# Modulation products in four column groups of a bank of their own, and scores two softmax steps ahead, in a two-layer hybrid backbone

## The edit

A modulation unit becomes 256 rows of `w_mod` by 1024 result columns of one part, again 1 MB. Its eight products (two slices of rows by four groups of 256 result columns) write four column groups, 32 partitions each, of bank 7, which collects a whole part over four units; the ring of banks for all other jobs shrinks from four to three. The stationary operand is widened from 2 to 32 columns, the other 30 zero. The bias is added once for a part, over 128 partitions, with its row, bias and gain spread over partitions 0, 32, 64, 96 and 1, 33, 65, 97. The scores of step n+2 instead of n+1 are made in step n, behind the transposes instead of ahead of them; VectorE takes its maximum of step n+2 behind the copy of step n; ScalarE's exponential stays one step ahead. In the tail ScalarE does the step's exponential ahead of the tail's other parts. Small index constants are read from one table.

```diff
-MU = D // MW
+MU = KD // 2
...
-        scol = sb("scol", [P, KD, 2])
+        scol = sb("scol", [P, KD, 32])
...
+        NRING = 3
+        macc = psum[7]
...
-            if n >= 4:
-                pe.wait_ge(*emptied(*jobs[n - 4]))
-            return psum[4 + n % 4]
+            if n >= NRING:
+                pe.wait_ge(*emptied(*jobs[n - NRING]))
+            return psum[4 + n % NRING]
...
-                c0 = part * D + u * MW
-                dense_load(("mod", l, pu), wide(io["w_mod"][l, :, c0:c0 + MW]))
+                dense_load(("mod", l, pu), lambda slot: [
+                    (slot[:, 0:2 * D].rearrange("p (k n) -> p k n", k=2),
+                     io["w_mod"][l, u * 256:(u + 1) * 256, part * D:(part + 1) * D].rearrange("(p k) n -> p k n", k=2))])
...
             def mod_out(ml, part, u):
...
-                did(dve.tensor_tensor(row[:, sl], full("mod", ml, part, u)[0:2, 0:MW], row[:, sl], ALU.add),
-                    "w_dve", "mod", ml, part, u)
...
+                if u < MU - 1:
+                    return
+                row, bias_, gain, at = mod_rows(ml, part)
+                dve.wait_ge(*past(f"mbias{at}", ml, part))
+                dve.wait_ge(*past("w_full", "mod", ml, part, u))
+                did(dve.tensor_tensor(row, macc[:, 0:MW], bias_, ALU.add), "w_dve", "modp", ml, part)
...
@@ VectorE, one attention step
-                        if n + 1 < len(lst):
-                            na_max(n + 1)
+                        na_finish(n)
+                        if n + 2 < len(lst):
+                            na_max(n + 2)
                         for j, ct in mine[:1]:
                             tap(j, ct)
-                        na_finish(n)
...
@@ TensorE
             def mod_unit(ml, part, u):
-                b = take(pe, "mod", ml, part, u)
                 pe.wait_ge(*landed("mod", ml, (part, u)))
+                if u == 0 and mod_before(ml, part):
+                    pe.wait_ge(*emptied("modp", *mod_before(ml, part)))
                 w = slabs(("mod", ml, (part, u)))
-                for kk in range(KD):
-                    mm = pe.matmul(b[0:2, 0:MW], scol[:, kk, :], w[:, kk * MW:(kk + 1) * MW], start=kk == 0, stop=kk == KD - 1)
+                for k in range(2):
+                    for g in range(4):
+                        mm = pe.matmul(macc[32 * g:32 * g + 32, 0:MW], scol[:, 2 * u + k, :], w[:, k * D + g * MW:k * D + (g + 1) * MW],
+                                       start=(u, k) == (0, 0), stop=(u, k) == (MU - 1, 1))
...
@@ TensorE, one attention step
-                        if n + 1 < len(lst):
-                            scores(n + 1)
...
                         full(mm, "pt", l, h, t)
+                        if n + 2 < len(lst):
+                            scores(n + 2)
                         for ml, (part, u) in share(mod_units(l), n, len(lst)):
                             mod_unit(ml, part, u)
```

More of the change, by code:

```diff
@@ L94, in constants @@
     parts["window"] = np.where((ck >= c0) & (ck < c0 + NKW), 0.0, -1e30)
-    parts["iota4"] = np.tile(np.arange(NG), (P, 1))
-    parts["iota16"] = np.tile(np.arange(E), (P, 1))
-    parts["iotab"] = np.tile(np.arange(TAB), (P, 1))
     parts["iota64"] = np.tile(np.arange(U), (P, 1))
@@ L154, in build, with iota @@
         const = sb("const", [P, NCONST])
+        def iota(n):
+            return cst("iota64")[:, 0:n]
         def cst(name):
@@ L272, in build @@
         jobs = []
+        NRING = 3
+        macc = psum[7]
         def bank_of(key):
-            return psum[4 + known.get(("order",), {}).get(key, 0) % 4]
+            return psum[4 + known.get(("order",), {}).get(key, 0) % NRING]
         def take(pe, *key):
@@ L328, in mod_rows, with mod_before, spread @@
             at = 2 + seq.index((ml, part)) % 2
-            return rows[0:2, at, :], rows[0:2, 5 - at, :], at, 5 - at
+            return [rows[:, at, i * MW:(i + 1) * MW] for i in range(3)] + [at]
+        def mod_before(ml, part):
+            seq = [x for seq in [MOD_EARLY] + [mod_late(l) for l in range(DEPTH)] for x in seq]
+            n = seq.index((ml, part))
+            return seq[n - 1] if n else None
+        def spread(x, s_):
+            return x[s_::32, :]
         def mod_units(l):
@@ L635, in _ @@
             pool.memset(bacol[:, :, :], 0.0).then_inc(*up("fill", "bacol"))
+            pool.memset(scol[:, :, :], 0.0).then_inc(*up("fill", "scol"))
+            pool.memset(rows[:, 2:4, :], 0.0).then_inc(*up("fill", "rows"))
             pool.memset(tb[:, :], 0.0).then_inc(*up("fill", "tb"))
             def mod_load(ml, part, what):
-                row, gain, at, gain_at = mod_rows(ml, part)
-                dst, at, src = {"bias": (row, at, io["b_mod"][ml:ml + 1, part * D:(part + 1) * D]),
-                                "gain": (gain, gain_at, io["g_mix" if part == 1 else "g_ffn"][ml:ml + 1, :])}[what]
+                _, bias_, gain, at = mod_rows(ml, part)
+                dst, src = {"bias": (bias_, io["b_mod"][ml, part * D:(part + 1) * D]),
+                            "gain": (gain, io["g_mix" if part == 1 else "g_ffn"][ml, :])}[what]
                 for s_ in range(2):
-                    pool.dma_start(dst[s_:s_ + 1, :], src).then_inc(*dma(f"mrow{at}", ml, part, what))
+                    pool.dma_start(spread(dst, s_), src.rearrange("(g n) -> g n", g=4)).then_inc(*dma(f"m{what}{at}", ml, part))
             def mod_parts(seq, behind=lambda j: None, meanwhile=lambda: None):
@@ L650, in gained @@
                     return j < len(seq) and seq[j][1] in (1, 4)
+                if (0, 1) == seq[0]:
+                    pool.wait_ge(*past("fill", "rows"))
                 mod_load(*seq[0], "bias")
@@ L659, in mod_parts @@
                     pool.wait_ge(*past("modrow", ml, part))
-                    pool.dma_start(modd[ml, :, part * D:(part + 1) * D], mod_rows(ml, part)[0]).then_inc(*dma("modd", ml, part))
+                    for s_ in range(2):
+                        pool.dma_start(modd[ml, s_, part * D:(part + 1) * D].rearrange("(g n) -> g n", g=4),
+                                       spread(mod_rows(ml, part)[0], s_)).then_inc(*dma("modd", ml, part))
                     if gained(j) and j + 1 < len(seq):
@@ L896, in na_exp @@
                     did(act.activation(na_sc(b)[:, 0:kn], full("s", l, h, t)[:, 0:kn], ACT.Exp,
-                                       bias=stat[:, 16 + b:17 + b], accum_out=stat[:, 20 + b:21 + b]),
+                                       bias=stat[:, 16 + n % 4:17 + n % 4], accum_out=stat[:, 20 + n % 4:21 + n % 4]),
                         "w_act", "s", l, h, t)
@@ L942, in _ @@
                 for n_, parts in tail_steps(l):
+                    na([n_])
                     for part in parts:
                         tail(part)
-                    na([n_])
                 n = streams_out(l)
@@ L1138, in _ @@
             dve.wait_ge(*past("csilu"))
-            did(dve.tensor_copy(scol[:, :, :], full("scol")[:, 0:2 * KD].rearrange("p (k s) -> p k s", s=2)), "w_dve", "scol")
+            dve.wait_ge(*past("fill", "scol"))
+            did(dve.tensor_copy(scol[:, :, 0:2], full("scol")[:, 0:2 * KD].rearrange("p (k s) -> p k s", s=2)), "w_dve", "scol")
             def mod_out(ml, part, u):
[L1143 to L1146, removed]
-                did(dve.tensor_tensor(row[:, sl], full("mod", ml, part, u)[0:2, 0:MW], row[:, sl], ALU.add),
-                    "w_dve", "mod", ml, part, u)
[L1149 to L1155, removed]
+                if u < MU - 1:
[4 more added lines that the diff above has]
+                did(dve.tensor_tensor(row, macc[:, 0:MW], bias_, ALU.add), "w_dve", "modp", ml, part)
+                own()
+                if part in (1, 4):
+                    dve.wait_ge(*past(f"mgain{at}", ml, part))
+                    did(dve.scalar_tensor_tensor(row, row, 1.0, gain, ALU.add, ALU.mult), "modrow", ml, part)
+                else:
+                    did(dve.engine_nop(), "modrow", ml, part)
             for ml, part in MOD_EARLY:
@@ L1254, in na_max @@
                     h, t = lst[n]
-                    did(dve.tensor_reduce(stat[:, 16 + n % 2:17 + n % 2], full("s", l, h, t)[:, 0:T if t < NX else CTX],
+                    did(dve.tensor_reduce(stat[:, 16 + n % 4:17 + n % 4], full("s", l, h, t)[:, 0:T if t < NX else CTX],
                                           AX.X, ALU.max, negate=True), "nmax", l, h, t)
@@ L1264, in na_finish @@
                     did(dve.tensor_copy(na_pt(b)[:, 0:kn], full("pt", l, h, t)[:, 0:kn]), "w_dve", "pt", l, h, t)
-                    did(dve.reciprocal(stat[:, 20 + b:21 + b], stat[:, 20 + b:21 + b]))
+                    did(dve.reciprocal(stat[:, 20 + n % 4:21 + n % 4], stat[:, 20 + n % 4:21 + n % 4]))
                     own()
@@ L1270, in na_out @@
                     o_ps = full("no", l, h, t)
-                    did(dve.tensor_scalar(nout3[:, t, h * DH:(h + 1) * DH], o_ps[:, 0:DH], stat[:, 20 + n % 2:21 + n % 2], None,
```

(19 more changed lines are left out.)

## The computation

```python
s_lat = jax.nn.silu(c)
s_ctx = jax.nn.silu(c_ctx)[None]
for l in range(DEPTH):
    mx = jnp.split((s_lat @ w_mod[l] + b_mod[l])[:, None, :], 6, axis=-1)
    mc = jnp.split((s_ctx @ w_mod[l] + b_mod[l])[:, None, :], 6, axis=-1)
    hx = rmsnorm(x, g_mix[l]) * (1 + mx[1]) + mx[0]
    hc = rmsnorm(xc, g_mix[l]) * (1 + mc[1]) + mc[0]
    px, pc = hx @ w_in[l], hc @ w_in[l]          # q, k, v, gates of three mixers
    # gated linear attention (4 heads, both directions, chunked scan)
    # softmax attention (6 heads of 64; latent rows see latent window + context)
    # depthwise convolution over 31 taps
    x = x + mx[2] * (mixers(px, pc) @ w_out[l])
    h2x = rmsnorm(x, g_ffn[l]) * (1 + mx[4]) + mx[3]
    x = x + mx[5] * moe(h2x)                     # 16 experts, top 2
    # the context rows go the same way in layer 0 only
return rmsnorm(x, g_final)
```

## The kernel as it stood

| | |
|---|---|
| time, median of 3 (lowest to highest) | 2133.13 us (2129.0 to 2134.38) |
| profiled execution | 2141.59 us |
| its span | 2139.7 us |
| TensorE matmul busy | 1838.2 us, 86% |
| TensorE weight load busy | 1113.6 us, 52% |
| VectorE busy | 546.0 us, 26% |
| ScalarE busy | 298.7 us, 14% |
| GpSimd busy | 161.4 us, 8% |
| mean granted TensorE clock | 0.919 |
| moved from and to HBM | 551.03 MB, mean 258 GB/s |
| chain of waits, largest shares | PE 65%, DMA 21%, DVE 8% |
| modulation matmuls (line 1590) | 197.1 us busy |

### One profiled run, no edit

One profiled execution on the slowest core, in us unless ns is written; L12 is line 12 of the kernel. 1 busy time (PEld: TensorE's weight loads), 2 busy tenths in 40 slices (PEclk: granted clock), 3 DMA queues, 4 the chain that ended last, 5 costly groups with the idle time before them and its releaser, 6 DMA issues.

```text
span 2139.7 us, 49746 instructions
## 1 busy us (share of the span) xinstructions
PE 1838.2 (86%) x21464; PEld 1113.6 (52%) x21464; DVE 546.0 (26%) x1057; ACT 298.7 (14%) x595; POOL 161.4 (8%) x286
## 2 busy tenths in 40 slices
PE   6699998989699998899977399899769998878983
PEld 2478544445466664466534288444446664434551
DVE  0434566543300000000000645665320000000002
ACT  0232212111000000000000342212100000000001
POOL 3300000000000000000001330000000000000000
PEclk9799987898799999999998699878879999999996
DMA  8552233373046999999995494223827999999995
GB/s 267 152 166 70 79 119 99 119 292 141 16 179 259 360 408 406 408 403 395 409 407 187 149 226 137 97 89 125 327 73 296 383 409 406 413 406 408 408 407 201
DMA packets 159428, 551.03 MB, mean 258 GB/s; under 512 B 18314, under 2 KB 95180, under 8 KB 110212
## 3 DMA queue, kind: packets, MB, share of 16 engines
q1 hardware_dynamic: 127956, 487.88, 58.7%
q0 software_dynamic: 17040, 49.66, 8.2%
q10 hardware_dynamic: 14368, 12.59, 1.9%
HBM read 521.01 MB, written 29.07 MB: 257 GB/s over the span
## 4 chain that ended last, share of the span: by engine, by line
PE 65%; DMA 21%; DVE 8%; issue 2%; SPq 2%; ACT 2%; ACTq 0%; POOL 0%; DVEq 0%; POOLq 0%
PE ps L1875 20%; DMA arena<-in_w_down 13%; PE ps L1890 10%; PE ps L1638 7%; PE ps L1590 7%; DMA arena<-in_w_up 4%; PE ps L1632 4%; PE ps L1796 4%; DMA dring<-in_w_mod 2%; PE ps L1676 2%; PE ps L1855 2%; PE ps L1731 1%; DVE arena L1282 1%; DMA arena<-in_w_gate 1%; PE ps L1690 1%
## 5 line engine op out<-in xcount | busy, mean ns | idle before, releaser
L1875 PE MATMUL ps<-arena 128*32 128x256 f32 x11264 | 646.1, 385 | 66.6 <-DMA arena<-in_w_gate 38.2
L1875 PEld LDWEIGHTS ps<-arena 128*32 128x32 f32 x11264 | 358.0, 111 | 339.1 <-DMA arena<-in_w_gate 56.6
L1890 PE MATMUL ps<-arena 128*32 128x256 f32 x5632 | 331.3, 384 | 30.2 <-DMA arena<-in_w_down 24.3
L1890 PEld LDWEIGHTS ps<-arena 128*32 128x32 f32 x5632 | 179.3, 111 | 159.2 <-issue 41.7
L1555 DVE TENSOR_TENSOR arena<-arena,ps 128x256 f32<-128x256 f32 x88 | 33.1, 417 | 805.2 <-ACT arena L975 805.2
L1590 PE MATMUL ps<-dring,scol 128*2 128x256 f32 x768 | 197.1, 417 | 14.0 <-DMA dring<-in_w_mod 14.0
L1590 PEld LDWEIGHTS ps<-dring,scol 128*2 128x2 f32 x768 | 66.8, 91 | 133.4 <-issue 59.3
L975 ACT ACTIVATE arena<-ps 128x256 f32<-128x256 f32 x88 | 29.0, 381 | 564.0 <-PE ps L1875 564.0
L1638 PE MATMUL ps<-hT_hi,sub_hi 128*128 128x512 f32 (+2 forms) x240 | 92.9, 387 | 6.4 <-DVE sub_lo L1171 6.4
L1549 DVE COPY arena<-ps 128x512 f32<-128x512 f32 x46 | 31.8, 691 | 249.4 <-PE ps L1855 249.4
L1171 DVE TENSOR_TENSOR sub_lo<-dring,sub_hi 128x768 fp32r<-128x768 f32 (+2 forms) x54 | 55.8, 1036 | 150.8 <-ACT sub_hi L845 150.8
(11 more groups left out here) (243 smaller groups left out, 1650.5 us busy)
## 6 DMA issues: line engine op xcount, KB each, us to landing
arena<-in_w_gate SPq DMA_DIRECT2D x128, 1024.0 KB, 14.2
arena<-in_w_up SPq DMA_DIRECT2D x128, 1024.0 KB, 16.3
arena<-in_w_down SPq DMA_DIRECT2D x128, 1024.0 KB, 20.9
dring<-in_w_mod SPq DMA_DIRECT2D x48, 1024.0 KB, 5.3
dring<-in_w_in SPq DMA_DIRECT2D x12, 1536.0 KB, 10.7
yd<-arena ACTq DMA_DIRECT2D x176, 64.0 KB, 7.8
rows<-modd POOLq DMA_DIRECT2D x20, 512.0 KB, 6.5
dring<-in_w_out SPq DMA_DIRECT2D x4, 1536.0 KB, 6.3
```

The lines of the kernel that those rows point to most:

```text
L1875: mm = pe.matmul(psum[j][32 * g:32 * g + 32, at:at + QW], xT3[:, kk, 32 * j:32 * j + 32], w[:, c * D + g * QW:c * D + (g + 1) * QW], start ...
L1890: mm = pe.matmul(psum[3 + j][32 * g:32 * g + 32, 0:QW], gT4[:, j, c, 32 * m:32 * m + 32], w[:, c * D + g * QW:c * D + (g + 1) * QW], start ...
```

## Measured

Run time stayed within half a per cent, up by 0.33%.

| | before | changed |
|---|---|---|
| time, median of 9 (lowest to highest) | 2134.38 us (2129.0 to 2136.97) | 2140.03 us (2136.63 to 2149.23) |
| span of the profiled execution | 2139.7 us | 2142.1 us |
| mean granted TensorE clock | 0.919 | 0.879 |
| TensorE matmul busy | 1838.2 us | 1771.3 us |
| VectorE busy | 546.0 us | 532.6 us |

The ratio is 1.0033, 95% interval 1.0018 to 1.0048: the changed kernel is slower by a third of a per cent, where 2057 us was forecast.

A forecast was written before the change was run, and what follows sets the result against it. The prediction took TensorE to bound the mixer stages and loads the early units. From 2133 us it subtracted 68 us for the mixer stages and 8 us for the early units: 2057 us, between 2022 and 2092 us 8 times in 10.

The forecast's parts named there:

- That TensorE sets the pace in the mixer stages, and a modulation unit falls from 4.1 to 0.9 us: Mixer stages: TensorE is busy 43 to 47 of 50 us; smaller units free 128 us of its time there.
- That about 68 of the 128 us in the mixer stages come through: Mixer stages: of 128 us freed on TensorE, 68 us shorten the time, about 40 in layer 0, 28 in layer 1.
- The 60 us held back: Mixer stages: the part of TensorE's freed 128 us not let through, for VectorE's work, engine round trips and the new order's wait.
- as the prediction had it for VectorE: Mixer stages: VectorE, busy 57 to 68%, and round trips between engines take over once TensorE is relieved.
- That the scores of step n+2 need the exponential of step n+1, 3.6 us behind VectorE's clamp: A group's first attention step: with three banks, scores wait for an exponential ScalarE issues 3.6 us after VectorE's clamp ends.
- That VectorE then waits for the scores in its maximum: Attention steps: VectorE's maximum waits for the scores delayed by the late exponential; no separate size given.
- That the early stage gains some 8 us: Eight early load-bound modulation units: 4 KB instead of 1 KB rows and a last unit 3 us shorter give some 8 us.
- The way to slower that was named: Mixer stages and following projection: three banks and later scores chain engines, idle TensorE gets half clock; 2150 us, slower chance 0.03.

## Afterwards

### Why the prediction was wrong

**The main cause.** The change is two changes that cancel. The new modulation products alone made the kernel 63 us faster (2072.05 us against 2135.01 us). Scores and maxima two steps ahead, put on top, cost 68 us again (2140.03 us). Of these, 49 us hang on one wait: at the start of each group of the linear attention TensorE stands 5.3 to 9.6 us, 59.1 us at the eight starts, mostly before the scores of step n+2, since the next of the three banks holds the scores of step n+1, which ScalarE's exponential empties only behind the group's own eight exponentials. With that one exponential moved ahead of the group and nothing else touched, TensorE's waits for the attention exponential fell from 72.6 to 13.6 us and the kernel took 2090.67 us. In the changed kernel the mixer stages, where TensorE's products fell by 102.9 us, are as long as before (237.6 and 167.0 us against 233.5 and 164.1): TensorE's idle time there rose by 63.9 us, from 40.1 to 104.0, and its other matmuls, the same as before, by 46.1 us, from 194.4 to 240.5, at a granted clock of 0.66 and 0.64 instead of 0.87 and 0.81. These 7 us more use up the 7 us won ahead of the first scores.

**That TensorE sets the pace in the mixer stages, and a modulation unit falls from 4.1 to 0.9 us** (the step took the new cost from the experts' matmuls, which have the same form). Right in kind. At the full clock a new unit took 1.07 us, at half clock 1.9 us, where the old one took 3.6 us at the full clock and up to 5.7 us below it; the profile has 75.3 us for all 48 where 44 was forecast, since most of them ran at half clock. Freed were 121.8 us, where 154 would follow. That TensorE sets the pace held for the products alone: it was busy 277 of the 342 us of the two stages. The Trainium skill says in "TensorE: Matmul & The Clock Gate", Part 3 (Packing small matmuls), that matmuls whose outputs lie in different column groups run side by side; the trace agrees, sixteen instructions of 379 ns or more in 1.07 us.

**That about 68 of the 128 us in the mixer stages come through.** This was the step that failed: the two stages together became 7.0 us longer, not 68 us shorter. The 60 us held back were one sum for everything. The wait of the new order was only named in it, never priced, and the slower clock was in no term of it, only in the way to slower. What the stages lost was 110 us: 63.9 us to idle time and 46.1 us to other matmuls that ran slower. For the products by themselves the sum was nearer: with the order of the attention steps put back they shortened the two stages by 25.1 and 30.4 us, 55.5 us together, where 40 and 28 were forecast. There the other matmuls took 30.5 us more (194.4 to 224.9) and the idle time rose by 25.0 us (40.1 to 65.1). TensorE's longest wait was then for VectorE's copy of the transposes (42.8 us, before 12.2), as the prediction had it for VectorE.

**That the scores of step n+2 need the exponential of step n+1, 3.6 us behind VectorE's clamp.** The mechanism was right, the mis-sized term was its length and how often it comes. TensorE waits not from the clamp's end but from the end of its transposes. The 3.6 us leave out VectorE's four differences and the clamp, 2.9 us, which come first, and with the modulation unit and the value product now behind the scores nothing of TensorE's fills the time. The trace of before had all of it: in a group's first step the transposes ended at 318.3 us and the exponential of the next step at 325.3 us, 7.0 us apart. Eight group starts at 7.0 us are 56 us, and the changed kernel waited 59.1 us at them. Priced so, the sum would have been 2133 - 68 - 8 + 56 = 2113 us, an estimate, with two thirds of the miss gone. That VectorE then waits for the scores in its maximum held too: 69.8 us in the changed kernel, 32.4 us before.

**That the early stage gains some 8 us.** Right. The last unit landed and was done at 45.8 us instead of 55.9, and the first scores began 7.1 us earlier (218.8 against 225.9 us), in the three other kernels with the new early stage 8.6 to 11.2 us earlier. That the longer rows did it is not shown. From 20 to 30 us the loads moved 299 GB/s before and 366 GB/s after at nearly the same DMA share (1.08 and 1.05), with rows of 4 KB instead of 1 KB; but other loads run in this stretch too, and from 10 to 20 us the kernel before reached 366 GB/s with its rows of 1 KB, against 380 GB/s after:

```profile
20.00:30.00 10.00, 3.13 (x14) 1.03 (x13) 0.41 (x1) 0.00 (x0) 0.80 (x1) 0.87 1.08 299
```

```profile
20.00:30.00 10.00, 2.02 (x20) 0.67 (x24) 0.85 (x2) 0.00 (x0) 1.91 (x2) 1.00 1.05 366
```

(the first is of the kernel before, the second of the changed one; last three columns: granted clock, DMA share, GB/s).

**The way to slower that was named,** engines chained step by step and half the clock, with 2150 us, had 3%: that was what happened, with 2140.03 us, and both of its halves are in the time. The wait is the first: without it the stages' idle time fell by 31.8 us (104.0 to 72.2), and its own 59 us came back in part as waits for VectorE. The clock is the second, and the two hang together: with the wait gone, TensorE's matmuls in the stages took 18.4 us less as well (300.6 to 282.3 us), at a granted clock of 0.69. Raising the clock alone didn't pay. Zeros multiplied in the first wait of each group made TensorE's own matmuls in the mixer stage of layer 0 10.7 us shorter, but took longer than the idle time that they replaced, and the stage was only 2.8 us shorter, while taking the wait away made it 24.3 us shorter. Between the changed kernel and the products alone the stages differ by 62.5 us, 38.9 us of it idle time and 23.6 us slower matmuls; how much of the second the wait brings about, no run shows by itself.

### What to carry to other kernels

When a lookahead grows by a step, write down for each engine at which place in its program the bank or buffer of the step ahead is released, and price the longest stretch in between; an engine that works in program order holds that release behind everything ahead of it. Here an exponential moved ahead of the eight of its group was worth 49 us. When two changes arrive together, price each by itself: a gain and a loss of 60 us look like nothing in the time. And time taken off the busiest engine is worth what the waits and the clock leave of it: with the new products alone in the kernel they took 129.5 us less (197.1 to 67.6 us), which gave 63 us. So compare the busy time of the work that was not touched, too: in the changed kernel TensorE's other matmuls had grown by 54.9 us.

### What the runs showed of the hardware

TensorE's clock fell from 1.00 to 0.50 inside one idle time of 9.1 us and then stayed at 0.50 until 318 us, although TensorE was busy without a gap from 291 to 318 us; no run here says why it stayed so long. The Trainium skill has the fall in "TensorE: Matmul & The Clock Gate", Part 1: the clock gate of an idle TensorE passes half of the pulses, 1.2 GHz of 2.4. The trace agrees on that, with 0.50.

What the clock costs can be read from equal work at either level: four transposes took 0.60 us at 1.00 and 1.11 us at 0.50, a new modulation unit 1.07 and 1.94 us. The mean granted clock of a whole run doesn't give it: the products alone ran at 0.909, lower than before (0.919), and were 63 us faster; filling the wait raised it from 0.879 to 0.91 and made the mixer stage of layer 0 only 2.8 us shorter.
